# A 31-tap depthwise convolution on TensorE: 128x128 diagonal matmuls replaced by 64x64 tiles

### What does this kernel compute?

```python
SEQ, C_WIDTH, C_KERNEL, DEPTH = 2048, 256, 31, 2

def trunk_layer(x, p, hist_a, hist_c, lw):
    x = x + 0.5 * rms_norm(swiglu(rms_norm(x, f1_pre), f1_wg, f1_wu, f1_wd), f1_post)
    h = rms_norm(x, m_pre)
    z = h @ w_in
    a_val, a_c, a_b, b_u, b_v, c_val, c_gate = jnp.split(z, SPLITS, axis=-1)
    ...                                     # y_a: conv of 3 taps; y_b: spatial gating
    fc = jnp.concatenate([hist_c, c_val * jax.nn.sigmoid(c_gate)], axis=1)   # (N, 30+T, 256)
    y_c = jax.nn.silu(layer_norm(depthwise_causal_conv(fc, c_cw) + c_cb, c_lng, c_lnb))
    mix = jnp.concatenate([y_a, y_b, y_c], axis=-1) @ w_out
    x = x + rms_norm(mix, m_post)
    x = x + 0.5 * rms_norm(swiglu(rms_norm(x, f2_pre), f2_wg, f2_wu, f2_wd), f2_post)
    gate = jax.nn.sigmoid(rms_norm(x, e_pre) @ e_wg)
    x = x + rms_norm(gate * (p @ e_wp), e_post)
```

### Which lines change?

Each diagonal 128x128 matrix is cut into its two 64x64 diagonal blocks. The even taps go from partition half h to the same half of PSUM (`j = h`), the odd taps from half h to the other half (`j = 64 - h`). Half h of the input writes its own bank (`cva` for h = 0, `cvb` for h = 64), so a convolution now holds two banks, and has 62 matmuls in place of 31. They are issued in rounds of four, as one operation of the scheduler (`MMB`) that nothing can be put into; for the piece of 272 the 16-column matmuls follow in the same operation. For each half ScalarE moves the even sum with the bias into CB, then VectorE adds the odd sum from the other partition half. `fx`, which tells the scheduler which bytes an operation touches, takes the offset within the partition. Both halves of CB have the same such bytes, so their four operations are ordered one after another.

```diff
@@ -136,12 +136,12 @@
 def fx(ap):
     es = ESZ[ap.dtype]
     dims = list(ap.ap)[1:]
-    runs = [(ap.offset, ap.offset)]
+    o = ap.offset % list(ap.ap)[0][0]
     if not dims:
-        runs = [(ap.offset, ap.offset + 1)]
+        runs = [(o, o + 1)]
     else:
         st, n = dims[-1]
-        runs = [(ap.offset, ap.offset + (n - 1) * st + 1)]
+        runs = [(o, o + (n - 1) * st + 1)]
         for st, n in reversed(dims[:-1]):
             if st == 0 or n == 1:
                 continue
@@ -598,17 +598,24 @@
     PS = [es.enter_context(nc.psum_tensor(f"PS{i}", [128, 512], F32)) for i in range(8)]
     POOLS = {"mm": PS, "st": PS, "scr": SCR, "sq": SQS, "ring": RING}
 
-    def bv(buf, lo, hi, p=128):
+    def bv(buf, lo, hi, p=128, p0=0):
         ez = 2 if buf.cls in ("sq", "ring") else 4
         if buf.cls == "ring":
-            return Acc(buf, [(0, 1)], lambda: POOLS["ring"][buf.phys][0:p, lo:hi])
+            return Acc(buf, [(0, 1)], lambda: POOLS["ring"][buf.phys][p0:p0 + p, lo:hi])
         if buf.cls in ("mm", "st"):
-            return Acc(buf, [(0, 1)], lambda: POOLS[buf.cls][buf.phys][0:p, lo:hi])
-        return Acc(buf, [(lo * ez, hi * ez)], lambda: POOLS[buf.cls][buf.phys][0:p, lo:hi])
+            return Acc(buf, [(0, 1)], lambda: POOLS[buf.cls][buf.phys][p0:p0 + p, lo:hi])
+        return Acc(buf, [(lo * ez, hi * ez)], lambda: POOLS[buf.cls][buf.phys][p0:p0 + p, lo:hi])
 
     def MM(out, lhsT, rhs, n, start, stop, prio, acq=(), tag="", after=()):
         S.add("pe", lambda e: e.matmul(out.build(), lhsT.build(), rhs.build(), start=start, stop=stop),
               r=[lhsT, rhs], w=[out], dur=max(n, 64) / 2400.0 + 0.003, prio=prio, acq=acq, tag=tag, after=after)
+
+    def MMB(items, dur, prio, acq=(), tag=""):
+        def fn(e):
+            for out, lhsT, rhs, start, stop in items:
+                ins = e.matmul(out.build(), lhsT.build(), rhs.build(), start=start, stop=stop)
+            return ins
+        S.add("pe", fn, r=[x for it in items for x in it[1:3]], w=list({id(it[0].key): it[0] for it in items}.values()), dur=dur, prio=prio, acq=acq, tag=tag)
 
     def ACT(out, in_, func, n, prio, bias=None, scale=None, acq=(), sbuf=False, tag="", hint=None, alt=None):
         kw = {}
@@ -1103,14 +1110,20 @@
                 gcv = wC.g + skew(si) + 0.6
                 cbr, csq = [Buf("sq"), Buf("sq")], [Buf("sq"), Buf("sq")]
                 for ch in range(2):
-                    cv = Buf("mm")
-                    for k in range(31):
-                        MM(bv(cv, 0, npr), fx(DIAGC[:, ch, k, :]), fx(FCX[:, ch, t0_ + k:t0_ + k + npr]), npr, k == 0, k == 30, (1, gcv),
-                           acq=[cv] if k == 0 else (), tag=f"convC{si}")
-                    if nsa:
-                        for k in range(31):
-                            MM(bv(cv, npr, n), fx(DIAGC[:, ch, k, :]), fx(FCS[:, ch, k, :]), nsa, k == 0, k == 30, (1, gcv), tag=f"convC{si}")
-                    ACT(fx(CB[:, ch, 0:n]), bv(cv, 0, n), AF.Identity, n, (0, gcv), bias=vec(l, V_CCB + ch), scale=1.0)
+                    cva, cvb = Buf("mm"), Buf("mm")
+                    items = []
+                    for lo, hi, src in ((0, npr, None),) + (((npr, n, FCS),) if nsa else ()):
+                        for k in range(0, 31, 2):
+                            for h, bank in ((0, cva), (64, cvb)):
+                                for j, kk in ((h, k), (64 - h, k + 1)):
+                                    if kk < 31:
+                                        rhs = FCX[h:h + 64, ch, t0_ + kk:t0_ + kk + npr] if src is None else FCS[h:h + 64, ch, kk, :]
+                                        items.append((bv(bank, lo, hi, 64, j), fx(DIAGC[h:h + 64, ch, kk, h:h + 64]), fx(rhs), kk < 2, kk > 28))
+                    MMB(items, 16 * (n / 2400.0 + 0.06) * (2 if nsa else 1) * (n if not nsa else (n + 64) / 2) / n, (1, gcv), acq=[cva, cvb], tag=f"convC{si}")
+                    for h, bank in ((0, cva), (64, cvb)):
+                        half = fx(CB[h:h + 64, ch, 0:n])
+                        ACT(half, bv(bank, 0, n, 64, h), AF.Identity, n, (0, gcv), bias=fx(VECt[h:h + 64, l * NVL + V_CCB + ch:l * NVL + V_CCB + ch + 1]), scale=1.0)
+                        TT_(half, half, bv(bank, 0, n, 64, 64 - h), ALU.add, n, (0, gcv))
                     ACT(bv(cbr[ch], 0, n), fx(CB[:, ch, 0:n]), AF.Copy, n, (0, gcv), sbuf=True, acq=[cbr[ch], csq[ch]])
                     ACT(bv(csq[ch], 0, n), fx(CB[:, ch, 0:n]), AF.Square, n, (0, gcv), sbuf=True)
                 mp, ep = Buf("st"), Buf("st")
```

### What did one profiled run look like?

How to read it: one execution, slowest core, us unless ns; L and a number is a source line. 1 busy time by engine, 2 the same in 40 slices (tenths; PEclk the granted TensorE clock), 3 DMA queues, 4 the chain that set the end, 5 groups by cost and what they waited for, 6 DMA issues and landing times.

```text
span 2725.4 us, 42948 instructions; the slowest of 8 cores (2715.8 to 2725.4 us)
## 1 busy us (share of the span) xinstructions
PE 2606.9 (96%) x14611; PEld 1436.1 (53%) x14848; DVE 1079.7 (40%) x2365; ACT 1034.1 (38%) x1858; POOL 548.8 (20%) x812
## 2 busy tenths in 40 slices
PE   6999999999899999999879999999989999999995
PEld 3676566666566656676534444444434444444442
DVE  2223664215621466421652136541164115652135
ACT  3113474126612356422741135631263124651135
POOL 0051212004305211200420411110052222030014
PEclk9999999999999999999989999999999999999998
DMA  8354323334245532333574443334343434324341
GB/s 160 62 88 87 59 49 63 73 64 81 54 75 84 91 59 45 71 69 65 101 171 78 77 90 52 58 62 77 63 76 64 81 68 81 63 47 78 65 75 62
DMA packets 50611, 203.74 MB, mean 75 GB/s; under 512 B 10304, under 2 KB 17760, under 8 KB 35520
## 3 DMA queue, kind: packets, MB, share of 16 engines
q0 software_dynamic: 32064, 178.81, 37.2%
q1 hardware_dynamic: 18336, 22.18, 2.7%
HBM read 371.12 MB, written 9.63 MB: 140 GB/s over the span
## 4 chain that ended last, share of the span: by engine, by line
PE 90%; ACT 3%; issue 3%; DVE 2%; DMA 2%; POOL 1%; SPq 0%; DVEq 0%; ACTq 0%; POOLq 0%
PE PS L610 90%; ACT L486 1%; ACT SCR L634 1%; DMA XT<-xT 1%; DVE SCR L652 1%; POOL XT L645 1%; DMA RING<-W 0%; DMA yT<-SCR 0%; ACT SQS L634 0%; ACT PS L634 0%; ACT R L634 0%; SPq L673 0%; DMA ysT<-SCR 0%; DVE R L652 0%; DVE SCR L645 0%
## 5 line engine op out<-in xcount | busy, mean ns | idle before, releaser
L610 PE MATMUL PS<-R,RING 128*128 128x512 bf16 (+2 forms) x8664 | 1600.2, 340 | 41.1 <-ACT SCR L634 15.2
L610 PEld LDWEIGHTS PS<-R,RING 128*128 128x128 bf16 x8800 | 863.5, 98 | 713.1 <-issue 62.0
L610 PE MATMUL PS<-HIDR,RING 128*128 128x512 bf16 (+2 forms) x4099 | 749.4, 337 | 4.9 <-issue 0.6
L634 ACT ACTIVATE SCR<-PS 128x512 f32<-128x512 f32 (+2 forms) x688 | 351.6, 519 | 998.2 <-PE PS L610 974.7
L645 DVE TENSOR_TENSOR HIDR<-SCR,PS 128x512 bf16<-128x512 f32 (+2 forms) x460 | 267.9, 584 | 902.6 <-PE PS L610 897.1
L610 PEld LDWEIGHTS PS<-HIDR,RING 128*128 128x128 bf16 x4160 | 406.3, 98 | 325.0 <-issue 3.2
L673 POOL DMA_DIRECT2D RING<-W x192 | 105.6, 550 | 1790.9 <-PE PS L610 1753.9
L634 ACT ACTIVATE SQS<-PS 128x512 bf16<-128x512 f32 (+2 forms) x240 | 123.9, 516 | 436.9 <-PE PS L610 436.0
L645 POOL TENSOR_TENSOR XT<-XT,SCR 128x512 f32<-128x512 f32 (+2 forms) x176 | 196.9, 1132 | 236.6 <-DVE SCR L652 194.5
L652 DVE SCALAR_TENSOR_TENSOR R<-XT,VECT,PS 128x512 bf16<-128x512 f32 (+2 forms) x312 | 179.0, 636 | 74.1 <-ACT PS L634 57.9
L486 ACT ACT_TABLE_LOAD x159 | 204.0, 1283 | 2.8
(11 more groups left out here) (90 smaller groups left out, 994.6 us busy)
## 6 DMA issues: line engine op xcount, KB each, us to landing
RING<-W POOLq DMA_DIRECT2D x116, 1024.0 KB, 8.8
RING<-W POOLq DMA_DIRECT2D x64, 704.0 KB, 6.0
XT<-xT SPq DMA_DIRECT2D x12, 512.0 KB, 8.8
RING<-W POOLq DMA_DIRECT2D x8, 768.0 KB, 6.5
yT<-SCR SPq DMA_DIRECT2D x24, 256.0 KB, 2.4
XT<-xT SPq DMA_DIRECT2D x8, 256.0 KB, 10.4
RING<-W POOLq DMA_DIRECT2D x4, 512.0 KB, 5.0
R<-xT SPq DMA_DIRECT2D x8, 256.0 KB, 8.0
```

Source lines behind the costliest of these rows:

```text
L610: S.add("pe", lambda e: e.matmul(out.build(), lhsT.build(), rhs.build(), start=start, stop=stop), r=[lhsT, rhs], w=[out], dur=max(n, 64) / ...
L634: return e.activation(out=out.build(), in_=in_.build(), func=func, **k2)
```

### How fast was the old version?

| | before |
|---|---|
| time, median of 3 | 2728.62 us (2728.07 to 2729.52) |
| the profiled execution's own time | 2728.12 us |
| its span on the slowest core | 2725.4 us |
| mean granted TensorE clock, share of full | 0.984 |
| TensorE matmuls busy | 2606.9 us |
| VectorE busy | 1079.7 us |
| ScalarE busy | 1034.1 us |

### What was expected?

TensorE, 96% busy with 90% of the chain of waits, was taken to set the end. Ideal savings of 51 us, less 4, 5 and 6 us, left about 36 us less: 2692 us, between 2666 and 2746.

### Did it help?

New time over old: 0.994, so faster.

The change took 2712.01 us (median of 4, 2710.79 to 2716.01) against 2729.07 us for the kernel before, a ratio of 0.994 with a 95% interval of 0.9923 to 0.9957: 17 us faster, half of what was forecast.

What follows compares the result with a forecast made beforehand.

Steps and rivals of the forecast that it cites:

- the longer eviction: After each convolution: 0.69 us eviction becomes four dependent steps; 6 us taken back, shared with the batch that can't be broken up.
- Four tiles stream at once: Convolution matmuls: 62 on 64x64 tiles run in 16 rounds, half the time, ideally 38 + 13 = 51 us off.
- The rival, tiles that take turns: Convolution: tiles sharing a row or column half alternate, nothing gained, about 2744 us; chance of slower overall 0.22.
- The 16-column part: 16-column matmuls of the convolution: 62 pairs at 30 ns, four times, over 31; 4 us taken back.
- The changing of tiling: Around 20 batches: draining, changing the tiling and weight loads that show; 5 us taken back.
- the unbroken batch of matmuls: Convolution batch: statistics' matmuls can no longer break it up; within the 6 us taken back for the longer tail.
- That every convolution's time lies on the path: All 20 convolutions: savings counted as 12 times 6.7 to 3.5 us and 8 times 3.5 to 1.9, 51 us off.

### Why was the prediction half right?

The forecast was 2692 us, 36 less than before, with the range from 2666 to 2746; it came to 2712, 17 less. The direction was right and so was what the tiles save; one cost was put far too low. The main cause of the shortfall is the longer eviction: it was put at 6 us, and with the single eviction of before on the same tiles the kernel took 2690.1 us in place of 2712.0, so the added steps cost about 22 us (20 when each is compared with the kernel before beside it). That is 14 to 16 of the 19 us that are missing.

**Four tiles stream at once: right.** Two 512-column convolutions fell from 13.4 to 7.10 us, one of 256 columns from 3.4 to 1.94; over all 20 that is about 50 us where 51 was forecast. The Trainium skill, on the page "TensorEngine Tiling (Array Packing)" under "Key Properties", says that tiles operate independently and that different tiles can load weights and multiply in parallel; this trace agrees, with 0.22 us for a round of four. The rival, tiles that take turns, did not come true.

**The 16-column part: wrong sign, small.** Twice as many matmuls were to cost 4 us more, at the 30 ns for a weight load and a matmul read from 128x128. This did not carry over: on the tiles 62 pairs take 0.74 us, 12 ns each, so it is 0.2 us shorter per block than before (0.93).

**The changing of tiling: not what was lost.** With draining and weight loads it was put at 5 us. TensorE's waits put down to issue rose from 1.4 us to 3.7 in all; most single ones around a batch are 0.16 us.

**The longer eviction: the mis-sized term.** The one eviction became four ordered steps, and 6 us were set down for them and for the unbroken batch of matmuls, because VectorE is only 40% busy. That is a mean over the whole span. In the passage of the last mixer where the later piece's evictions lie, VectorE was busy for 15.35 of 26.90 us before and 20.30 of 27.70 after, and each add stood in its queue behind other operations: the first copy for the LayerNorm's statistics ended 5.7 us after the eviction began, 1.7 before. The unbroken batch was kept beside the old eviction, and there the kernel gained 37.3 us, where the forecast without its 6 us would be 42; so the batch and all else that was mis-sized come to about 5 us. The Trainium skill's page "TensorEngine Tiling (Array Packing)" warns under "PSUM Bottleneck" that after a fourfold TensorE speedup the PSUM copy may become the bottleneck. Here the convolution became twice as fast, TensorE stayed 95% busy over the span, and the added eviction steps still took 22 us, so the warning holds here in a weaker form.

**That every convolution's time lies on the path: wrong for the later pieces with this eviction.** The sum counted all 20. With tiles in the first piece only (8 convolutions) the kernel gained 19.3 us; with tiles in the later pieces only (12) it lost 3.7. The later ones lie in a passage of about 27 us between the first piece's output projection and the next feed-forward block (26.9 us before, 27.7 after), whose end waits for the first piece's norm and residual on ScalarE, VectorE and GpSimd. Their shorter time became idle time, 2.6 to 7.7 us in the last mixer, and the granted clock fell within the passage (0.87 on the mean in place of 1.00). In the traces it is gained where the later piece's own output projection is ready to fill the gap: with half the taps left out of the later pieces, on the matmuls and the eviction of before, 14.7 of about 28 us came through, and its output projection started 23.1 us into the passage. In the kernel with the change it started only 3 us after the passage had ended (2393.95 against 2390.80), and with the old eviction on the tiles again within it, 23.1 us in. So the long eviction and the passage work together, and their costs are not to be added.

What stays open is whether the length of the eviction, its work, the PSUM banks that it holds longer or the order that the scheduler made of it counts more. The delay alone, made with two small DMAs and longer than in the change, took 2706 us, and the work alone, off the chain, 2708, against 2690 with neither and 2712 with both. The kernels with only one of the two end so near each other that a lucky order in the kernel at 2690 us is not ruled out either: no kernel held the order fixed.

### What carries over to other kernels?

Before counting a shorter stage as gain, find in the timeline what ends the stretch that it lies in: if that is another engine's chain, the shorter stage is only filling, and what counts is how soon the work after it is ready to fill in its place. A mean busy share says nothing about room in that stretch; read it from a window. When matmuls get cheaper by splitting their sums, the price is paid in the evictions: count these steps in the queue where they stand, not by their own duration.

### What did the runs show of the hardware?

Four 64x64 tiles streamed 512 columns each in 0.22 us a round, the time of one 128x128 stream, with two tiles reading the same 64 partitions at different offsets and each half of the rows writing its own bank. With 16 columns a weight load and a matmul took 12 ns on average over 62, less than half of the 30 ns on 128x128; that is about 48 ns for each of the four tiles. Weight loads of a 64x64 tile had a median of 107 ns beside 97 for 128x128, and this did not show in the rounds. After 7.7 us idle in a 27.7 us passage the granted clock was at its lower level, 1.2 GHz in place of 2.4, for part of it and of the next 13 us, on means of 0.87 and 0.89; in the same passage before, with 2.6 us idle, it stayed at 1.00 and fell behind a wait of 1.97 us at its end (0.88 over the next 13 us). What the level costs was seen in one kernel, which did the second bank's work at the lowest priority: 62 tile matmuls of 512 columns took 6.49 us at a mean clock of 0.55, after two waits of 1.69 and 1.52 us, and 3.64 us in the kernel without that work.
